# One low half of a late weight moved from an attention step to behind the mixing, in a hybrid convolution and attention block

### Which function is being tuned?

```python
for l in range(DEPTH):                      # DEPTH = 1
    h = rmsnorm(x, norm_pre_g[l])
    proj = h @ w_in[l]
    u_c, z_c, q, k, v, z_a, g = split_cols(proj)
    y_c = conv_branch(u_c, z_c, ...)
    o = diff_attention(q, k, v, lam, lambda_init, subln_g[l])   # 4 heads, two softmax maps each
    y_a = (o * jax.nn.silu(z_a)) @ w_attn_proj[l]
    gates = jax.nn.sigmoid(g.reshape(B, S, N_BRANCH, D_MODEL))
    mixed = gates[:, :, 0] * y_c + gates[:, :, 1] * y_a
    out = mixed @ w_out[l]
    x = x + rmsnorm(out, norm_post_g[l])
```

### What was edited?

VectorE makes each late low half one place further on in its list. Step 3 makes none any more. The slots in steps 4, 5, 6 and 7 now make chunks 1, 2, 3 and 4 (before: 2 to 5), the two slots behind the split of the first tile's attention make 5 and 6 (before: 6 and 7), and the two ahead of the mixing make 7 and 8 (before: 8 and 9). Behind the mixing there are now three: 9, then the split of the mixed rows, then 10 and 11 (before: 10, the split of the mixed rows, 11). ScalarE's list, TensorE's list and the loads are as they were.

```diff
-LATE_BY_STEP = {4: 2, 5: 3, 6: 4}
+LATE_BY_STEP = {4: 1, 5: 2, 6: 3}
@@ in VectorE's attention steps
             if s >= 3:
                 gate_out(s - 3)
-            if s == 3:
-                split_late(1)
             if s + 2 < STEPS:
                 split_query(s + 2)
             subtract_maps(s - 1)
@@ in the last step
             add_distance(last, *piece)
-        split_late(5)
+        split_late(4)
         invert_sum(last - 1)
@@ behind the last step
         copy_attention(0)
         split_attention(0)
+        split_late(5)
         split_late(6)
-        split_late(7)
         invert_sum(STEPS - 1)
         set_coefficient(STEPS - 1)
         subtract_maps(STEPS - 1)
         gate_out(STEPS - 2)
+        split_late(7)
         split_late(8)
-        split_late(9)
         dve.wait_ge(gate_back_loaded, 32)
         dve.wait_ge(conv_back_loaded, 16)
         mix(0, 0)
         mix(0, 1)
+        split_late(9)
+        split_mixed(0)
         split_late(10)
-        split_mixed(0)
         split_late(11)
         gate_out(STEPS - 1)
```

### What does the profiler show before the change?

The page is one execution under the profiler, slowest core; times in us unless marked ns, Lnnn a source line. Parts: engine busy times, 40 slices in busy tenths (PEclk is TensorE's granted clock), DMA queues, the critical chain, the costliest instruction groups (busy, mean ns, idle before and its releaser), DMA issues.

```text
span 421.3 us, 5415 instructions; the slowest of 8 cores (417.4 to 421.3 us)
## 1 busy us (share of the span) xinstructions
PE 400.8 (95%) x2052; PEld 338.3 (80%) x2052; DVE 274.0 (65%) x457; ACT 203.2 (48%) x307; POOL 62.2 (15%) x109
## 2 busy tenths in 40 slices
PE   1999999999999999999999999999999899899994
PEld 1999987888888888888878888888888678688783
DVE  1887978999977766425351264453378998987252
ACT  3857846617534533432930142333354985865120
POOL 0030102502000000205110031111110131321000
PEclk9999999999999999999999999999999999999999
DMA  6999935456547714812220452222102410492211
GB/s 183 310 290 321 325 121 177 172 181 192 179 144 224 222 61 155 299 50 96 100 100 2 111 189 100 98 70 72 61 2 56 173 71 7 173 273 71 81 50 50
DMA packets 17513, 59.06 MB, mean 140 GB/s; under 512 B 1872, under 2 KB 2512, under 8 KB 17232
## 3 DMA queue, kind: packets, MB, share of 16 engines
q1 hardware_dynamic: 16768, 57.42, 41.9%
q10 hardware_dynamic: 720, 1.30, 1.2%
HBM read 54.52 MB, written 4.19 MB: 139 GB/s over the span
## 4 chain that ended last, share of the span: by engine, by line
PE 78%; DVE 7%; issue 5%; DMA 5%; ACT 4%; SPq 0%; DVEq 0%; POOLq 0%; POOL 0%; ACTq 0%
PE banks L1526 65%; PE banks L1555 4%; PE banks L1599 3%; PE banks L1711 3%; DVE scores L1163 3%; PE banks L1731 2%; DMA conv_back<-conv_spill 2%; DMA own_all<-own_first 2%; DVE probs L1193 1%; DMA x_raw<-x_cols 1%; ACT x_hi L653 1%; DVE late_lo L1016 1%; ACT conv_out L684 1%; ACT probs_t L840 0%; ACT keys L703 0%
## 5 line engine op out<-in xcount | busy, mean ns | idle before, releaser
L1526 PE MATMUL banks<-kv_hi,x_hi 128*128 128x512 f32 x256 | 100.9, 394 | 0.0
L1526 PE MATMUL banks<-kv_lo,x_hi 128*128 128x512 f32 x256 | 99.8, 390 | 0.0
L1526 PE MATMUL banks<-kv_hi,x_lo 128*128 128x512 f32 x256 | 99.8, 390 | 0.0
L1526 PEld LDWEIGHTS banks<-kv_lo,x_hi 128*128 128x128 f32 x256 | 48.1, 188 | 10.3
L1526 PEld LDWEIGHTS banks<-kv_hi,x_hi 128*128 128x128 f32 x256 | 48.1, 188 | 9.9 <-DVE x_lo L1016 0.3
L1526 PEld LDWEIGHTS banks<-kv_hi,x_lo 128*128 128x128 f32 x256 | 48.1, 188 | 9.6
L1016 DVE TENSOR_TENSOR w_lo<-w_raw,w_hi 128x1024 fp32r<-128x1024 f32 x36 | 43.4, 1221 | 16.4 <-ACT w_hi L638 16.3
L1096 DVE SCALAR_TENSOR_TENSOR conv_out<-conv_in,small,conv_out 128x256 f32<-128x256 f32 x120 | 48.9, 479 | 0.0
L638 ACT CAST w_hi<-w_raw 128x1024 fp32r<-128x1024 f32 x35 | 36.1, 1046 | 24.1 <-DMA w_raw<-w_early 24.0
L703 ACT CAST keys<-banks 64x512 fp32r<-64x512 f32 x32 | 18.6, 582 | 59.4 <-PE banks L1599 59.0
L1108 DVE TENSOR_SCALAR values<-banks,value_scale 128x512 f32<-128x512 f32 x16 | 12.0, 751 | 40.8 <-PE banks L1526 40.6
(11 more groups left out here) (172 smaller groups left out, 682.8 us busy)
## 6 DMA issues: line engine op xcount, KB each, us to landing
w_raw<-w_early SPq DMA_DIRECT2D x35, 512.0 KB, 5.2
x_raw<-x_cols SPq DMA_DIRECT2D x16, 512.0 KB, 4.0
late_raw<-w_late SPq DMA_DIRECT2D x12, 512.0 KB, 4.7
rows_late<-x_rows SPq DMA_DIRECT2D x11, 512.0 KB, 5.1
kv_raw<-w_early SPq DMA_DIRECT2D x8, 512.0 KB, 15.9
rows_early<-x_rows SPq DMA_DIRECT2D x5, 512.0 KB, 5.1
b_raw<-w_early SPq DMA_DIRECT2D x4, 512.0 KB, 16.8
gate_spill<-gate_piece SPq DMA_DIRECT2D x4, 512.0 KB, 5.7
```

The lines of the kernel that those rows point to most:

```text
L1526: done = nc.tensor.matmul(out, a, w, start=first and part == 0, stop=last and part == 2)
```

### What were the times without the change?

| what | value |
|---|---|
| time, median of 3 runs | 422.33 us (421.77 to 422.77) |
| the profiled execution's own time | 423.35 us |
| its span, on the slowest of 8 cores | 421.3 us (the cores: 417.4 to 421.3) |
| TensorE products busy (PE) | 400.8 us, 95% |
| VectorE busy (DVE) | 274.0 us, 65% |
| ScalarE busy (ACT) | 203.2 us, 48% |
| chain that ended last, by engine | PE 78%, DVE 7%, issue 5%, DMA 5%, ACT 4% |
| granted TensorE clock | 0.998 to 1.0 on all cores |

### What was expected?

TensorE (95% busy) was taken to bound the kernel, waiting for VectorE where the change acts. 422.33 - 0.82 gave 421.5 us, with the added split free; 8 times in 10 between 420.8 and 422.3 us.

### What happened to the run time?

About level: a run takes 0.26% less time than it did.

The changed kernel takes 421.29 us (median of 7 runs, 420.57 to 421.83), the kernel before 422.41 us in the same comparison (7 runs, 421.37 to 422.95). The ratio is 0.9974 with a 95% interval of 0.9962 to 0.9986: 1.1 us faster, and clear of the noise. All ratios leave out the few executions in which some cores were granted a lower clock (one of 12 of the kernel with the freed split ahead of the mixing, two of the 30 of the kernel before that stand beside the experiments). The two profiled executions differ by more, 423.35 us against 421.12 us, and that difference needs an account of its own.

A forecast was written before the change was run, and what follows sets the result against it.

The forecast's parts named there:

- TensorE waits for VectorE in step 3, and the wait goes: Attention step 3: without VectorE's split the probabilities come 1.14 us earlier and TensorE's 1.08 us of idle goes.
- ScalarE lets only 0.82 us of it through: Attention step 3: ScalarE's first copy of the transposed probabilities can start only 0.82 us earlier, which limits the gain.
- The gain is carried unchanged to the end: Behind step 3: TensorE is busy almost without a gap for some 15 us, later steps move along; 0.82 us stays.
- The added split behind the mixing costs nothing: Behind the mixing: the added split ends at about 389.0 us, before the gate's 389.13 us start; cost nothing.
- The rival that ScalarE eats the whole gain while the added split holds up the output, 423.5 us: Step 3 and output products: no gain and plus 1.14 us, the strongest way to a slower end; slower given 0.07.

### Why was the prediction right, and where its terms were off?

The main cause of the gain: in attention step 3 TensorE stood for 1.08 us for probabilities that VectorE made only behind a split that held it for 1.14 us. With the split gone from there, the probabilities came 1.13 us earlier, and up to step 5's scores 0.94 us were won; another 0.25 us followed in step 6. The stretch from step 4's scores to TensorE's turn of the first tile's gated rows took 35.72 us instead of 36.92, 1.20 us less. The kernel went from 422.41 to 421.29 us (ratio 0.9974, interval 0.9962 to 0.9986). With the same VectorE time put back into step 3, and all else as changed, the stretch was back at 36.89 us and the ratio to the kernel before 1.0001 (0.9992 to 1.001): taking the split out of step 3 gave the whole gain, its part in step 6 included, and the new order behind the mixing gave none of it.

Point by point:

- **TensorE waits for VectorE in step 3, and the wait goes.** Right. Its idle before it transposes the probabilities was 1.08 us and is gone.
- **ScalarE lets only 0.82 us of it through.** Right in kind, a little small. ScalarE's first copy of the transposed probabilities came 0.89 us earlier, not 0.82 (0.92 us if both are taken from step 4's scores): it followed the instruction ahead of it before that one's printed end. Up to step 5's scores 0.94 us were won. That ScalarE was the limit was shown by taking one copy of a late high half out of its step 3: the copy of the probabilities began 0.22 us earlier against the scores, and the stretch fell by another 0.20 us, to 35.52 us.
- **The gain is carried unchanged to the end.** This step failed: step 6 added 0.25 us. VectorE took up that step's first scores 1.67 us after TensorE began them, and 1.32 us in the changed kernel, while both engines entered the step alike (its idle before them 1.64 and 1.29 us). A subtraction of only 0.16 us, put where VectorE was idle anyway, brought the 1.67 us back and made the stretch 35.97 us. So the delay does not come from the time of the split. What the three kernels with 1.67 us have in common is one VectorE subtraction more (and its wait) ahead of this instruction in the list; what makes that place slow is not shown. With it the terms are 0.94 + 0.25 = 1.19 us, which agrees with the 1.1 us timed. The rest of the step held: the load for the mixing moved along, issued 1.1 us after the turn of the gated rows in both profiles (371.6 - 370.5 and 370.4 - 369.3).
- **The added split behind the mixing costs nothing.** Right, but by luck: the reason given was wrong. The prediction took VectorE's idle of 1.25 us ahead of the last gate for room. It is none: with one split more the idle was still 1.17 us, with two more 1.08 us, and the gate moved by 1.05 us each time. The gate waits for a norm of GpSimd, and GpSimd's first operation for it did not end before VectorE's subtractions did. The real cover was TensorE, which turns the gated rows late: 2.74 us after the gate's end before (392.22 - 389.48), 1.71 us after with the change, 0.65 us after with still one more subtraction, and with that the ratio was still 0.9979 (0.9968 to 0.999). By these steps of 1.05 us a further one would no longer be covered; that is an estimate, not a run.
- **The rival that ScalarE eats the whole gain while the added split holds up the output, 423.5 us.** Neither half came true. ScalarE held back 0.2 us, and the output products waited for nothing behind the mixing.

The two profiles alone would have misled: between them the window of the mixing was 0.85 us shorter as well. Before, VectorE stood for 0.83 us ahead of the mixing, since the load of the convolution's branch had taken 10.0 us; in the profile after it took 9.1 us and landed just as VectorE came. In a kernel with the changed order it took 10.1 us and VectorE stood for 0.86 us. On the slowest cores of seven profiles the load took 8.6 to 10.1 us, and even within one execution, the profiled one before, the stand ahead of the mixing ranged from nothing to 1.20 us over the eight cores. So these 0.85 us belong to the execution and the core. The timed difference of 1.1 us is accounted for without them.

The place of the added split matters, though less clearly. With it ahead of the mixing instead of behind it the ratio was 0.9987 (0.9979 to 0.9996), half of the gain. In that kernel's trace the mixing began 1.08 us later against step 4's scores, and no core waited for the load. That the timed loss is smaller because the load holds up the mixing of the changed kernel in many executions (in its profile on four of eight cores, for 0.30 to 0.67 us) is argued, not shown.

### What carries over to other kernels?

Work on an engine that is not the bottleneck is worth moving where its end releases the bottleneck, and the rows tell how much: the bottleneck's idle is the ceiling, and the next engine in the line (here ScalarE, 0.2 us) can lower it. An idle stretch is room only if what ends it does not itself wait for the work that is put there; look at who makes the awaited value, and look for the cover where the delayed result is used (here TensorE, which took it 1.7 us later). Two profiles that differ by more than the timed runs hold an accident as well, and the row of a load's duration in several executions finds it.

### What did the runs show of the hardware?

A small operation of GpSimd on 128x1 in SBUF lasted until VectorE's run of subtractions of a late chunk had ended. The rows of the first operation of the last norm, before and after:

```profile
387.42 0.67 POOL L974 TENSOR_SCALAR o_eps<-row_sum,lam 128x1 f32<-128x1 f32 x1 [9.24 <-ACT banks L847]
```

```profile
385.39 1.73 POOL L974 TENSOR_SCALAR o_eps<-row_sum,lam 128x1 f32<-128x1 f32 x1 [8.38 <-ACT banks L847]
```

Its shortest time in the attention is 0.34 us; here it takes 0.67 us with one split behind the mixed rows' split, 1.73 us with two and 2.78 us with two and the extra subtraction (within 0.01 us on all eight cores). It ends 0.04 to 0.21 us after VectorE does: at 388.09 us where VectorE ends at 387.88 before, at 387.12 and 386.99 after, at 387.74 and 387.70 with one more. The Trainium skill's page "SBUF — State Buffer", section "SBUF: two separate sides", says that a VectorE operation with two SBUF inputs and a GpSimd operation that reads SBUF exclude each other on a shared pair of ports for a whole instruction. The traces agree. They also show that GpSimd did not get in between these subtractions, which follow each other directly. That is no rule for every such pair: between the two subtractions of the last step's maps it did, in the kernel before as in all the others. There the first subtraction ended at about 376.57 us (375.29 + 1.28), the second ran to 377.78, and GpSimd's operation, begun inside the first, ended at 376.70:

```profile
375.29 2.49 DVE L1193 SCALAR_TENSOR_TENSOR probs<-scores,coef 128x1024 f32<-128x1024 f32 x2
375.46 1.24 POOL L977 TENSOR_SCALAR o_var<-o_ssq,o_eps 128x1 f32<-128x1 f32 x1
```

What makes the difference is not shown.

The other is the delay of 0.35 us at one place in VectorE's list: 1.67 or 1.68 us in the three kernels that have one subtraction more ahead of that instruction, 1.32 or 1.33 us in the four others, on all eight cores of each and whatever the time was. Its cause stays open. The traces hold a hint: on a DMA queue that the profile marks as "instruction" a transfer begins shortly behind that VectorE instruction in every profile, 0.60 to 0.64 us after its start in the three slower kernels (0.87 us on one core) and 1.03 to 1.55 us after it in the four others. Whether that transfer has to do with the delay is not shown.
